# A two-layer encoder trunk with grouped mixture of experts: warm-up, first expert by token tile, another order of h, and paired weight transfers

**Trace summary.** The page is one execution under the profiler, slowest core; times in us unless marked ns, Lnnn a source line. Parts: engine busy times, 40 slices in busy tenths (PEclk is TensorE's granted clock), DMA queues, the critical chain, the costliest instruction groups (busy, mean ns, idle before and its releaser), DMA issues.

```text
span 654.6 us, 7142 instructions
## 1 busy us (share of the span) xinstructions
PE 632.8 (97%) x2726; PEld 281.1 (43%) x2726; DVE 295.9 (45%) x781; ACT 151.3 (23%) x339; POOL 18.4 (3%) x37
## 2 busy tenths in 40 slices
PE   6999999999999999999999999999999999999993
PEld 5854554563333333333334455555333333343331
DVE  0020412478345354353366356667535435336366
ACT  1030352242121121121322052334121021021122
POOL 2040200000000000000000000100000000000000
PEclk9999999999999999999999999999999999999998
DMA  8999937076999999999999991947999999999981
GB/s 298 388 404 327 424 164 292 29 251 260 422 420 422 420 421 421 419 423 420 419 417 412 422 381 66 373 144 266 400 422 421 423 418 422 422 419 422 421 356 65
DMA packets 41446, 231.42 MB, mean 353 GB/s; under 512 B 10169, under 2 KB 10169, under 8 KB 15810
## 3 DMA queue, kind: packets, MB, share of 16 engines
q1 hardware_dynamic: 36976, 230.72, 86.6%
q10 hardware_dynamic: 4434, 0.21, 0.5%
HBM read 229.87 MB, written 1.05 MB: 353 GB/s over the span
## 4 chain that ended last, share of the span: by engine, by line
PE 94%; DVE 4%; DMA 1%; ACT 1%; issue 0%; SPq 0%; DVEq 0%; ACTq 0%
PE pb L684 34%; PE pb L480 21%; PE pb L714 16%; PE pb L539 5%; PE pb L736 4%; PE pb L849 2%; PE pb L657 2%; PE pb L430 1%; PE pb L437 1%; PE pb L659 1%; PE pb L448 1%; DMA ring<-in_w_in_a 1%; DVE bufC L1497 1%; PE pb L895 1%; PE pb L606 1%; PE pb L490 1%
## 5 line engine op out<-in xcount | busy, mean ns | idle before, releaser
L480 PE MATMUL pb<-ring,hT 128*128 128x512 f32 x320 | 144.5, 597 | 0.1
L714 PE MATMUL pb<-ring,bufC 128*64 128x512 f32 x512 | 116.4, 596 | 0.9 <-DVE bufC L1497 0.9
L684 PE MATMUL pb<-ring,hT 128*64 128x512 f32 x512 | 113.5, 593 | 0.0
L684 PE MATMUL pb<-ring,bufB 128*64 128x512 f32 x480 | 106.4, 593 | 1.9 <-DVE bufC L1506 1.9
L1497 DVE STREAM_TRANSPOSE bufC<-bufC 32x128 f32<-32x128 f32 x256 | 103.0, 402 | 3.8
L1523 DVE COPY bufA<-pb 32x512 f32<-32x512 f32 x64 | 43.7, 682 | 118.1 <-PE pb L714 117.1
L480 PEld LDWEIGHTS pb<-ring,hT 128*128 128x128 f32 x320 | 58.4, 190 | 64.3 <-issue 62.3
L684 PEld LDWEIGHTS pb<-ring,hT 128*64 128x64 f32 x512 | 36.4, 137 | 71.5 <-issue 71.5
L714 PEld LDWEIGHTS pb<-ring,bufC 128*64 128x64 f32 x512 | 34.8, 137 | 68.1 <-issue 65.3
L684 PEld LDWEIGHTS pb<-ring,bufB 128*64 128x64 f32 x480 | 33.9, 137 | 69.3 <-issue 65.4
L1073 ACT ACTIVATE bufA<-pb 32x512 f32<-32x512 f32 x64 | 37.8, 590 | 111.1 <-PE pb L714 110.3
(11 more groups left out here) (254 smaller groups left out, 421.3 us busy)
## 6 DMA issues: line engine op xcount, KB each, us to landing
ring<-in_w_gu SPq DMA_DIRECT2D x124, 1024.0 KB, 21.2
ring<-in_w_down SPq DMA_DIRECT2D x64, 1024.0 KB, 20.8
ring<-in_w_in_a SPq DMA_DIRECT2D x11, 1024.0 KB, 19.0
ring<-in_w_out_a SPq DMA_DIRECT2D x4, 1024.0 KB, 21.4
ring<-in_w_q_b SPq DMA_DIRECT2D x4, 1024.0 KB, 23.1
ring<-in_w_out_b SPq DMA_DIRECT2D x4, 1024.0 KB, 23.5
bufA<-in_w_gu SPq DMA_DIRECT2D x2, 1024.0 KB, 6.0
hT<-in_w_gu SPq DMA_DIRECT2D x2, 1024.0 KB, 8.2
```

Source lines behind the costliest of these rows:

```text
L480: last = mm(pb[bank][:, :], hT[:, k, t * P:(t + 1) * P], slot(i0 + k // 2)[0][:, k % 2, c * HALF:(c + 1) * HALF], start=k == 0, stop=k == ...
L684: last = mm(pb[0][c * 64:(c + 1) * 64, :].rearrange("p (a n) -> p a n", a=2), xe[m % 2][:, k, g * SLOTS:(g + 1) * SLOTS], w.rearrange("p ( ...
L714: last = mm(to[c * 64:(c + 1) * 64, :], heT[u == EXPERTS - 1][:, (2 * hf + j) * 64:(2 * hf + j + 1) * 64], w[:, j, c * HALF:(c + 1) * HALF ...
```

**Timings so far.**

| what | before |
|---|---|
| median time of 3 runs | 656.67 us (656.49 to 656.79) |
| the profiled execution, its span | 656.37 us, 654.6 us |
| granted TensorE clock, mean | 0.996 of full speed |
| busy share of the span | TensorE 97%, its weight loads 43%, VectorE 45%, ScalarE 23% |
| chain that ended last | TensorE 94%, VectorE 4%, DMA 1%, ScalarE 1% |
| TensorE's waits in total | input x 3.7, first weights 2.6, L1506 1.9, L1523 1.8, L1319 1.2, L1497 0.9 us |
| DMA, 10 to 80 us (most rows 4 KB long) | 386 GB/s |
| DMA, 165 to 225 us (rows 8 KB long) | 422 GB/s |
| DMA, 80 to 145 us (ring full) | 184 GB/s |

**Task.**

```python
def _layer_norm(x, g, b): ...       # (x - mean) * rsqrt(var + eps) * g + b

def _grouped_moe(x, w_router, b_router, w_gu, w_down):
    t = x.reshape(B * S, D)
    probs = jax.nn.softmax((t @ w_router).astype(jnp.float32), axis=-1)
    ...                              # best group of 4 experts, its top 2, weights w normalised
    gate = (jax.nn.one_hot(idx, N_EXPERTS, dtype=jnp.float32) * w[..., None]).sum(1)
    out = jnp.zeros_like(t)
    for e in range(N_EXPERTS):       # w_gu[e]: 1024 x 1024, w_down[e]: 512 x 1024
        g, u = jnp.split(t @ w_gu[e], 2, axis=-1)
        y = (jax.nn.silu(g) * u) @ w_down[e]
        out = out + gate[:, e:e + 1].astype(y.dtype) * y
    return out.reshape(B, S, D)

def reference(...):
    h = x
    for layer in range(DEPTH):       # DEPTH = 2
        mix = mLSTM mixer (layer 0) or sliding-window attention over a shared K/V (layer 1)
        h = _layer_norm(DN_ALPHA * h + mix, ln_g[layer, 0], ln_b[layer, 0])
        ffn = _grouped_moe(h, w_router, b_router, w_gu[layer], w_down[layer])
        h = _layer_norm(DN_ALPHA * h + ffn, ln_g[layer, 1], ln_b[layer, 1])
    return h
```

**Change tried.** Five things. (1) TensorE runs 5 small matmuls on constants before x arrives and 4 more behind the first transposes. (2) The first expert of each layer runs its gate and up weights once per token tile, with 32 tokens as the stationary operand and four column groups at work on quarters of the weight columns: tile 0 where `stay_awake` stood, tile 1 where the whole expert stood; the VectorE transposes are fitted to that layout (`turn_first`), and expert 1 writes to another PSUM bank, without a wait for expert 0's product. (3) The norm ahead of the experts stores h with each chunk of 128 features contiguous (its centred input goes to a buffer of its own), so that the gather and the seed of the sums read it so. (4) The down weights of experts 1 to 14 and the gate and up weights of experts 5 to 14 come in transfers of 2 MB into two neighbouring slots, with 16 KB in a row, counted on one semaphore. (5) The rows of the gate and up weights are dealt to partitions in fours instead of twos, to match (3).

```diff
@@ -50,6 +50,12 @@
     return U_MOE[l] + (6 * u + 6 if u < EXPERTS - 1 else 92)
 
 
+DOWN_IN_ONE = range(1, EXPERTS - 1)
+UP_IN_TWO = range(5, EXPERTS - 1)
+WITH_ONE_BEFORE = frozenset([u_dn(l, u) + 1 for l in range(2) for u in DOWN_IN_ONE]
+                            + [u_gu(l, u) + q for l in range(2) for u in UP_IN_TWO for q in (1, 3)])
+
+
 def build(nc, x, w_in_a, b_gates_a, mh_norm_a, w_out_a, w_kv_shared, w_q_b, sinks_b, w_out_b,
           w_router, b_router, w_gu, w_down, ln_g, ln_b, rope, out):
     ctx = ExitStack()
@@ -61,7 +67,8 @@
             return ctx.enter_context(nc.semaphore(name))
 
 
-        ring = [sb(f"ring{n}", [P, 2, D]) for n in range(RING)]
+        pairs = [sb(f"ring{n}", [P, 4, D]) for n in range(RING // 2)]
+        ring = [pairs[n // 2][:, n % 2 * 2:n % 2 * 2 + 2, :] for n in range(RING)]
@@ -120,6 +127,7 @@
         pickg1 = bufC[:, 512:768].rearrange("p (t e s) -> p t e s", t=NT, e=2)
         ye1 = bufB[:, 0:D]
         xe1 = bufB[:, 1024:2048].rearrange("p (k s) -> p k s", k=KC)
+        centred = [bufC[:, 256 + n * HALF:256 + (n + 1) * HALF] for n in range(2)]
         act_g = [bufC[:, 768 + n * 256:768 + (n + 1) * 256] for n in range(2)]
         back = v_shift[:, 0, :]
         heT = [bufC[:, 1280:1536], bufC[:, 0:256]]
@@ -221,12 +229,28 @@
             return ring[i % RING], ring_in[i % RING]
 
         def landed(i):
-            return 16 * (i // RING + 1)
+
+            return 16 * sum(j not in WITH_ONE_BEFORE for j in range(i % RING, i + 1, RING))
 
 
         def x_before(l, m):
             return START + 15 * l + (4 * m - 1 if m else 0)
 
+
+        def up_bank(u):
+            return 1 if u == 1 else 0
+
+        def gate_half(u, a):
+
+            if u:
+                return pb[up_bank(u)][:, a * 256:(a + 1) * 256]
+            return pb[0][:, :].rearrange("p (t a n) -> p a t n", t=NT, a=2)[:, a]
+
+        def by_tile(u, ap):
+            return ap if u else ap.rearrange("p (t n) -> p t n", t=NT)
+
+        def by_chunk(ap):
+            return ap.rearrange("p (n j) -> p j n", j=4)
 
         def y_bank(u):
             return 2 if u < EXPERTS - 1 else 0
@@ -250,6 +274,22 @@
                     buf, got = slot(i0 + q)
                     free_slot(i0 + q)
                     sp.dma_start(buf[:, :, :], v[:, q]).then_inc(got, 16)
+
+            def load_up(i0, src):
+
+                if i0 + 1 in WITH_ONE_BEFORE:
+                    v = src.rearrange("(a p j) n -> p a j n", p=P, j=4)
+                    for a in range(src.shape[0] // HALF):
+                        i = i0 + 2 * a
+                        free_slot(i)
+                        free_slot(i + 1)
+                        sp.dma_start(pairs[i % RING // 2][:, :, :], v[:, a]).then_inc(slot(i)[1], 16)
+                    return
+                v = src.rearrange("(a p q j) n -> p a q j n", p=P, q=2, j=2)
+                for q in range(src.shape[0] // 256):
+                    buf, got = slot(i0 + q)
+                    free_slot(i0 + q)
+                    sp.dma_start(buf[:, :, :], v[:, q // 2, q % 2]).then_inc(got, 16)
 
             def load_side(l, n):
 
@@ -260,11 +300,16 @@
                     sp.wait_ge(pv_done, 4)
                 else:
                     sp.wait_ge(gated, 2)
-                sp.dma_start(side[n], w_gu[l, ORDER[1], (n + 2) * 256:(n + 3) * 256, :].rearrange("(p j) n -> p j n", j=2)
+                sp.dma_start(side[n], w_gu[l, ORDER[1], HALF:D, :].rearrange("(p q j) n -> p q j n", q=2, j=2)[:, n]
                              ).then_inc(side_in[n], 16)
 
             def load_down(i0, src):
 
+                if i0 + 1 in WITH_ONE_BEFORE:
+                    free_slot(i0)
+                    free_slot(i0 + 1)
+                    sp.dma_start(pairs[i0 % RING // 2][:, :, :], src.rearrange("(p j) n -> p j n", j=4)).then_inc(slot(i0)[1], 16)
+                    return
                 v = src.rearrange("(p q j) n -> p q j n", q=2, j=2)
                 for q in range(2):
                     buf, got = slot(i0 + q)
...
@@ -423,6 +468,10 @@
 
                 return src[:, t, k // 2 * 256:(k // 2 + 1) * 256].rearrange("p (n j) -> p j n", j=2)[:, k % 2]
 
+            def chunk_of(t, k):
+
+                return h[:, t, k * P:(k + 1) * P]
+
             def turn(src, n, t, j, bank0):
 
                 for kk in range(4):
@@ -516,6 +565,12 @@
                 pe.sem_inc(first, START)
 
 
+            def warm_up(n):
+                for _ in range(n):
+                    mm(pb[3][:, 0:P], ones[:, 0:1].to_broadcast([P, P]), ones[:, 0:1].to_broadcast([P, P]), start=True, stop=True)
+
+            pe.wait_ge(consts, 1)
+            warm_up(5)
             pe.wait_ge(consts, NCONST)
             def turn_x(j):
 
@@ -524,6 +579,7 @@
                     turn(h, 0, t, j, 4)
 
             turn_x(0)
+            warm_up(4)
             for k in range(KC):
                 if k == 3:
                     turn_x(1)
@@ -654,15 +710,16 @@
                     for k in range(4 * half, 4 * half + 4):
                         to, table = pb[bank][:, (k % 4) * P:(k % 4 + 1) * P], pick[m % 2][:, t, :, :].rearrange("p e s -> p (e s)")
                         if m:
-                            last = nc.tensor.transpose(to, rows_of(h, t, k), table)
+                            last = nc.tensor.transpose(to, chunk_of(t, k), table)
                         else:
-                            last = mm(to, rows_of(h, t, k), table, start=True, stop=True)
+                            last = mm(to, chunk_of(t, k), table, start=True, stop=True)
                     last.then_inc(x_got, 1)
 
                 def gate_up(u):
 
                     m, g = u // 4, u % 4
-                    pe.wait_ge(he_ready, E0 + u)
+                    if up_bank(u) == 0:
+                        pe.wait_ge(he_ready, E0 + u)
                     for k in range(KC):
                         if u and g == 0 and k == 4:
                             turn_table(m - 1)
@@ -681,13 +738,33 @@
                                 if k:
                                     pe.wait_ge(x_dve, l + 1)
                         for c in range(2):
-                            last = mm(pb[0][c * 64:(c + 1) * 64, :].rearrange("p (a n) -> p a n", a=2),
+                            last = mm(pb[up_bank(u)][c * 64:(c + 1) * 64, :].rearrange("p (a n) -> p a n", a=2),
                                       xe[m % 2][:, k, g * SLOTS:(g + 1) * SLOTS],
                                       w.rearrange("p (a c n) -> p c a n", a=2, c=2)[:, c],
                                       start=k == 0, stop=k == KC - 1)
                         if u == 1 and k == KC - 1:
                             last.then_inc(up1_done, 1)
                         elif k % 2 and not apart:
+                            last.then_inc(freed, 1)
+
+                def gate_up_first(t):
+
+                    if t == 0:
+                        pe.wait_ge(he_ready, E0)
+                    for k in range(KC):
+                        w = slot(u_gu(l, 0) + k // 2)[0][:, k % 2, :].rearrange("p (a c n) -> p c a n", a=2, c=4)
+                        if t == 0 and k % 2 == 0:
+                            need(u_gu(l, 0) + k // 2)
+                        if k % 4 == 0:
+                            if t and k:
+                                pe.wait_ge(x_dve, l + 1)
+                            else:
+                                pe.wait_ge(x_sb, x_before(l, 0) + (3 if t else 1 + k // 4))
+                        for c in range(4):
+                            last = mm(pb[0][c * BLOCK:(c + 1) * BLOCK, t * 256:(t + 1) * 256].rearrange("p (a n) -> p a n", a=2),
+                                      xe[0][:, k, t * BLOCK:(t + 1) * BLOCK], w[:, c], start=k == 0, stop=k == KC - 1,
+                                      skip_group_check=True)
+                        if t and k % 2:
                             last.then_inc(freed, 1)
 
                 def turn_table(m):
@@ -746,13 +823,12 @@
                 wait_hT(2 + 2 * l, 1)
                 route_rows(l, 1, range(4, KC)).then_inc(logits, 1)
                 gather(0, 2, 1)
-                stay_awake(3, 1)
-                stay_awake(3, 3)
+                gate_up_first(0)
                 place(l, 1)
                 gather(0, 1, 3)
                 pe.wait_ge(ln_ready, 2 * (2 * NT * l + 1) + 2)
                 gather(0, 3, 2)
-                gate_up(0)
+                gate_up_first(1)
                 for m in range(QUADS):
                     u, more = 4 * m, m + 1 < QUADS
                     gate_up(u + 1)
...
@@ -1078,7 +1154,7 @@
                         act.wait_ge(up1_done, l + 1)
                     else:
                         act.wait_ge(freed, u_gu(l, u) + 4)
-                    A(act_g[u % 2], pb[0][:, 0:256], ACT.Silu).then_inc(silu_done, 1)
+                    A(by_tile(u, act_g[u % 2]), gate_half(u, 0), ACT.Silu).then_inc(silu_done, 1)
 
                 take_hT(2 + 2 * l, 0, 0)
```

(50 more changed lines are left out.)

**After the run.** Change in run time: -1.5%.

The changed kernel takes 646.67 us (6 runs, 646.22 to 646.93) against 656.61 us of the kernel before on the same chip (6 runs): ratio 0.9847, 95% interval 0.9834 to 0.986, 9.9 us less. The profiled execution's span is 645.0 us, TensorE is busy 97% of it, and the granted clock is 0.995. It lies 0.5 us from the predicted 646.2 us.

A forecast was written before the change was run, and what follows sets the result against it. TensorE, busy 97% of the span, was taken as the bound; 8.8 us from the first experts, 1.2 from warm-up and 1.5 from the gathers sum to 11.5, less 1 lost: 646.2 us, range 642.5 to 651.5.

The forecast's parts named there:

- 1 us lost in waits for weights: At the layers' ends: 1 us of TensorE's 11.5 us sum taken as lost, since TensorE may wait for transfers.
- the step on what ends the stream earlier: At the end of the transfers: an earlier TensorE would wait there unless a higher rate ends the transfers earlier too.
- What bounds: Whole kernel: TensorE bounds it, busy 97% of the span; during the experts DMA is saturated too, at 422 GB/s.
- The slack: Last down transfer lands no sooner than 637.4 us, its matmuls need it at about 638.9: 1.5 us.
- First expert: Each layer: tile 0 replaces 3.61 us of useless matmuls, the rest shrinks from 7.09 to 3.6 us; 4.4 us saved.
- The bank of expert 1: Ahead of expert 1 in each layer: the wait of 0.94 us goes, counted within the 4.4 us.
- Warm-up: First 48 matmuls of 256 columns: 10.9 instead of 12.24 us, 1.2 us saved.
- Order of h: Gathers: cadence 0.145 us against 0.11 for transposes of contiguous data, over 160 records; 1.5 us taken.
- 2 MB transfers: Expert weights, 68 of 96 MB per layer: 1 to 4% more rate, up to 7 us per layer, freeing most gain.
- The way to the other side: Expert weights: pairs usable 2.5 us later for the first half; without better rate each quad waits, 660 us; slower 0.03.

**Why the prediction was right, and where its terms were off.**

The kernel got 9.9 us faster, and the main cause is the first expert of each layer: its token tile 0 is computed while TensorE would otherwise run useless matmuls and wait for the router's choice on tile 1, and expert 1 no longer waits for expert 0's product. Expert 1 starts 4.08 and 4.07 us earlier, relative to the work ahead of it, in the two layers. With the warm-up and this part alone the kernel took 648.56 us against 656.82 us of the kernel before on the same chip, 8.3 us less by the medians and 7.3 us by the ratio (0.9889, 0.9868 to 0.991). About 2 us of that are the warm-up, by the 2.2 us between the traces with it and without it.

The forecast was 10.5 us: 8.8 from the first experts, 1.2 from the warm-up and 1.5 from the order of h, less 1 us lost in waits for weights. The traces give 8.15, 1.40, 1.51 and 1.34 us, 9.67 us with a rest of 0.05. So the mechanism of the largest term held. That the total came within half a microsecond is in part luck, since the terms were off both ways, and the term for the order of h and the step on what ends the stream earlier don't hold as they were argued, as told below.

**What bounds.** The prediction had TensorE as the bound, with the stream of weights close behind, about 1.5 us before TensorE would wait at a layer's end. That was right for the kernel before. It never waited for expert weights; the changed one waits 0.86 and 1.13 us for the down weights of expert 14, and with all weights in 1 MB transfers it waits for each of the last four transfers of a layer. The slack would not have covered an expert 1 that starts 5.48 us earlier in layer 0; why most of the gain came through all the same is told under the 2 MB transfers.

**First expert, predicted 4.4 us per layer, measured 4.1.** The step "tile 0 in the place of 3.61 us of useless matmuls, and half the expert behind the gather" held to 0.1 us: a tile takes 3.66 us, since four groups of 32 columns fill the array as two of 64 do. The missing 0.3 us are in front of it: the norm's last step on VectorE now reads its input and PSUM with a step of four elements, 1.11 to 1.13 us instead of 0.73, so in layer 0 the wait ahead of tile 1's gather is 0.74 instead of 0.59 us and the gather 2.30 instead of 2.15 us. With h in plain order, and the norm's step at 0.74 us again, the wait is back at 0.59 us. The prediction had no term for that.

**The bank of expert 1, the step that was misread.** The prediction priced it at 0.94 us per layer, the wait that the trace before showed. That wait was short only because the first expert took 7.1 us and so hid VectorE's work on the router's lists. With the expert halved, VectorE takes up the product only at 157.79 us, and expert 1 would wait until 158.2. With the bank alone taken back the kernel took 653.89 us, 7.2 us more than the changed kernel: a wait of 4.05 us in layer 0, 1.7 us of slow clock behind it, and 2.11 us in layer 1. With the split alone taken back it took 653.98 us. About 0.5 us of each distance lies between the chips. Either one lost about 7 us, while the two together brought 8.15 us, so each is worth little without the other; a kernel without both was not run. The sum came out right since the prediction put both in: luck, as far as the price of the bank goes.

**Warm-up, predicted 1.2 us.** In the traces it brought the first expert forward by 1.4 us. Without it the kernel took 649.10 us, 2.4 us more, of which 0.2 us lie between the chips; the trace has the first expert 1.5 us later and 0.6 us more at layer 0's end. The first 48 matmul records of 256 columns took 12.24 us before, 12.70 us in that run and 10.63 us with the warm-up: 0.221 us a record, the full cadence, from the first one on. The Trainium skill, "TensorE: Matmul & The Clock Gate", section "What you observe", tells of matmuls that come about half as fast until TensorE has been at work for a while. The trace agrees: 8 transposes take 1.91 us at 3.9 us and 1.11 us at 19 us.

**Order of h, predicted 1.5 us.** TensorE's time did shrink so, by 0.70 and 0.81 us in the two layers. But the prediction's own figures don't give 1.5 us: a cadence of 0.145 against 0.11 us over 160 records is 5.6 us, and it took 1.5 without saying why. The new order brought 8 transposes from 1.22 to 1.09 us, 0.13 us for each of 12 half gathers, 1.5 us in all, and the 64 records of quad 0 about nothing; that the size fits is luck. And nearly all of it was given back a few microseconds later in the waits for weights, which cost 0.54 and 0.80 us. With no 2 MB transfers the kernel took 649.86 us with the new order and 648.56 with the old, on two chips and with overlapping intervals: alone, the order gained nothing that can be seen. What it does is to let the gate and up weights be dealt to partitions in fours, and so in rows of 16 KB. With h in plain order under that dealing the kernel took 655.45 us, as the weight loads of quad 0's gather went from 192 to 329 ns and the granted clock fell to 0.55 about their end.

**2 MB transfers, predicted 1 to 4% more rate and 1 us of loss left.** The rate in the experts rose from 421 to 427 or 428 GB/s, 1.4 to 1.7%, and the loss left was 1.34 us. But the step by which the prediction got there missed. It took the end of the stream as fixed unless the rate rose, so that the higher rate "frees most of the gain". With all transfers in 1 MB and h in its old order the rate stayed at 421 GB/s, and yet about 7 to 8 of the 9.9 us came through, with 2.3 us of waits for weights over both layers. The stream had started earlier: the first down weights behind the first expert were issued at 152.57 instead of 157.02 us, some 2 us of it by an earlier arrival at the experts, and the last of layer 0 at 305.8 instead of 309.7 us, since the first expert's matmuls are what frees the first slots. The Trainium skill, "DMA: Bandwidth & Descriptors", section "Where 436 GB/s comes from", puts the ceiling of the ports at 435 GB/s; the highest long stretch here has 428, which agrees, and by it, 435/422 as an estimate, no more than 3% was to be had beyond rows of 8 KB. With the pairs alone taken back the kernel took 3.2 us more, 2.6 us without the difference between the chips. Together with the order of h, the pairs are worth about 1.9 us, the distance from 648.56 to 646.67 us, which the interval of the former leaves uncertain by 1.4 us.

**The way to the other side.** The prediction feared that a pair, usable only when both halves have landed, would make every quad wait and cost the gain. TensorE waits for a pair only once in each layer, for the last. It waits for no other expert weights. Whether that last pair as two transfers would take the wait away was not tried.

**What to carry to other kernels.**

Work with no data dependence on a late decision (here the token tile that was routed first) belongs into the gap where an engine is only kept busy; but follow the consumer of its result on the other engines, since shortening one stage uncovers what it hid, here a wait of 4.05 us for VectorE where the trace before showed one of 0.94 us. Where a stream of transfers runs at its full rate until just before the end, time saved in the middle of the stage is lost again at its end (here 1.34 of 1.51 us); time saved ahead of the first slot that comes free is kept, because it starts the stream earlier (here, with the warm-up and the first expert alone, by 4.5 us and at an unchanged rate). A layout in memory can be worth nothing by itself and still pay for the larger transfers that need it.

**What the runs showed of the hardware.**

- Strided weight loads of float32, 128 by 128, median: as a matmul's stationary operand 192 ns contiguous, 196 with every second element, 329 with every fourth; as a transpose's 140, 209 and 211 ns. The Trainium skill, "SBUF — State Buffer", section "Door 1: The DMA port swizzle", says that SBUF is read in lines of 16 bytes and that two hits in a line are needed for full speed. The matmul's loads agree with it, the transpose's don't: there two hits in a line already cost as much as one.
- After 4.05 us without work TensorE's granted clock was 0.63 and 0.51 in two windows of 2 us from 158 us on, about the lower of its two levels, 1.2 of 2.4 GHz; after a wait of 2.11 us it stayed at 1.00. It also fell, to 0.60 and 0.55 from 152 us on, about the end of 16 gather records spread over 4.10 us (149.48 to 153.58 us) with slow weight loads, although the profile shows TensorE busy throughout. At the start of the kernel the rows of the profile give a granted clock of 1.00 while matmuls come at little over half the later cadence (8 transposes 1.91 against 1.11 us), so there the cadence has to be read.
- The drop behind the 4.05 us cost 1.7 us: 16 records took 5.35 in place of 3.65 us.
